# Layer norm and output product of the conformer half placed inside the long convolution of a two-layer hybrid model

**Trace summary.** One profiled execution on the slowest core, in us unless ns is written; L12 is line 12 of the kernel. 1 busy time (PEld: TensorE's weight loads), 2 busy tenths in 40 slices (PEclk: granted clock), 3 DMA queues, 4 the chain that ended last, 5 costly groups with the idle time before them and its releaser, 6 DMA issues. The chain is left out here.

```text
span 1532.8 us, 16122 instructions
## 1 busy us (share of the span) xinstructions
PE 1230.7 (80%) x6374; PEld 787.2 (51%) x6374; DVE 559.0 (36%) x1064; ACT 271.8 (18%) x510; POOL 198.0 (13%) x249
## 2 busy tenths in 40 slices
PE   6999898749739997872899968889897469988770
PEld 5785565525435554541688833344544445545440
DVE  2401476512221221114478970672522302211114
ACT  3001554401101111102221132011012011111101
POOL 1110021100031221113000020020000122221112
PEclk8999899869859999996799988999999579999996
DMA  8200106996168999984322200000290569999975
GB/s 263 87 15 1 17 13 230 323 306 257 48 247 322 417 418 418 419 349 164 127 70 82 101 0 0 0 1 1 80 377 0 226 243 413 418 417 418 418 261 186
DMA packets 72119, 312.31 MB, mean 204 GB/s; under 512 B 27528, under 2 KB 28040, under 8 KB 45352
## 3 DMA queue, kind: packets, MB, share of 16 engines
q1 hardware_dynamic: 57256, 276.80, 46.6%
q0 software_dynamic: 14464, 33.89, 6.1%
q10 hardware_dynamic: 320, 0.52, 0.1%
HBM read 299.97 MB, written 53.08 MB: 230 GB/s over the span
## 5 line engine op out<-in xcount | busy, mean ns | idle before, releaser
L595 PE MATMUL ps<-m_w,m_xgT 128*64 128x256 f32 x1056 | 251.2, 393 | 47.2 <-DMA m_w<-in_moe_w 42.5
L596 PE MATMUL ps<-m_w,m_xgT 128*64 128x256 f32 x1056 | 252.0, 394 | 0.0
L595 PEld LDWEIGHTS ps<-m_w,m_xgT 128*64 128x64 f32 x1056 | 147.0, 142 | 144.7 <-issue 86.1
L1661 PE MATMUL ps<-yT_c,c_w 128*128 128x264 f32 x640 | 146.8, 393 | 0.6 <-PEq L826 0.6
L596 PEld LDWEIGHTS ps<-m_w,m_xgT 128*64 128x64 f32 x1056 | 147.0, 142 | 0.0
L613 PE MATMUL ps<-m_w,m_hT 128*64 128x512 f32 x264 | 126.3, 601 | 16.9 <-issue 15.5
L1661 PEld LDWEIGHTS ps<-yT_c,c_w 128*128 128x128 f32 x640 | 123.8, 194 | 23.3 <-issue 1.5
L614 PE MATMUL ps<-m_w,m_hT 128*64 128x512 f32 x264 | 127.4, 605 | 0.0
L670 POOL DMA_INDIRECT ys_rows<-rows,m_y_rows x64 | 63.7, 996 | 369.1 <-DVE rows L643 363.7
L639 DVE COPY m_hT<-ps 128x128 f32<-128x128 f32 x66 | 19.2, 291 | 247.5 <-PE ps L605 247.5
L626 ACT ACTIVATE m_sg<-ps 64x256 f32<-64x256 f32 x66 | 24.8, 376 | 387.0 <-PE ps L596 387.0
(11 more groups left out here) (324 smaller groups left out, 1722.9 us busy)
## 6 DMA issues: line engine op xcount, KB each, us to landing
m_w<-in_moe_w SPq DMA_DIRECT2D x198, 1024.0 KB, 25.7
xs_rows<-in_zeros SPq DMA_DIRECT2D x24, 512.0 KB, 20.7
ys_rows<-in_zeros SPq DMA_DIRECT2D x24, 512.0 KB, 44.2
c_w<-in_wc SPq DMA_DIRECT2D x20, 512.0 KB, 3.5
a_w<-in_wa SPq DMA_DIRECT2D x13, 512.0 KB, 5.0
qkT<-in_a_w_out SPq DMA_DIRECT2D x8, 512.0 KB, 6.6
wo_c<-in_c_w_out SPq DMA_DIRECT2D x8, 512.0 KB, 6.5
h<-in_x SPq DMA_DIRECT2D x4, 512.0 KB, 7.2
```

Source lines behind the costliest of these rows:

```text
L595: pe.matmul(ps[C, bank, 0:HID], x[:, c, :], w1[r][:, c, :], start=c == 0, stop=c == KC - 1)
L596: last = pe.matmul(ps[UP, bank, 0:HID], x[:, c, :], w3[r][:, c, :], start=c == 0, stop=c == KC - 1)
L1661: last = pe.matmul(ps[:, 2 * s + n, 0:HT], wr[:, j % R, c, :], yT[:, c, n * HT:(n + 1) * HT], start=c == 0, stop=c == KC - 1)
```

**Timings so far.**

| what | value |
|---|---|
| median of 3 runs | 1535.33 us (1533.01 to 1536.9) |
| the profiled execution: own time, span | 1534.79 us, 1532.8 us |
| TensorE, VectorE, ScalarE busy | 1230.7, 559.0, 271.8 us |
| block of the long convolution | 892.4 to 1102.1 us |
| its filter stage, up to the first spectrum product | 892.4 to 923.3 us |
| layer norm and output block | 1102.4 to about 1196.7 us |
| mean granted TensorE clock | 0.902 |

**Computes.**

```python
def fft_long_conv(z, k_freq, bias):
    L = z.shape[1]
    zf = jnp.fft.rfft(z, n=2 * L, axis=1)
    y = jnp.fft.irfft(zf * k_freq[None], n=2 * L, axis=1)[:, :L]
    return y + z * bias

def hyena_conformer_mixer(y, w_in, ...):
    p = y @ w_in
    hy_in, cf_in = p[..., :(HY_ORDER + 1) * HY_WIDTH], p[..., (HY_ORDER + 1) * HY_WIDTH:]
    v, *gates = jnp.split(depthwise_conv(hy_in, short_w, short_b), HY_ORDER + 1, axis=-1)
    k_freq = jnp.fft.rfft(hyena_filters(T, ...), axis=0)
    z = v
    for o in range(HY_ORDER):                      # two orders
        z = gates[o] * fft_long_conv(z, k_freq[:, o], hy_bias[o])
    a, g = jnp.split(cf_in, 2, axis=-1)
    c = depthwise_conv(a * jax.nn.sigmoid(g), dw_w, dw_b)
    c = jax.nn.silu(layernorm(c, ln_g, ln_b))
    return jnp.concatenate([z, c], axis=-1) @ w_out

# per layer
h = h + mixer(rmsnorm(h, norm_mix[layer]))
h = h + hierarchical_moe(rmsnorm(h, norm_ffn[layer]), ...)
```

**Change tried.** The block of the long convolution now also loads the conformer weights, the gains and, after the last z spectrum, the z weights (into the `dft` table's place, and one chunk into `cc`). It makes the channel sums of `cc` first, the sums of the squares behind the first filter tile, and the output products of the conformer half behind the second and third filter product, in banks 6 and 7, each added to `h` by VectorE. The output block keeps the z products alone. `dft` is allocated in an outer scope. The semaphores of the first layer's attention are cleared and given back to make room.

```diff
-                s_tb, s_zb, ... , s_me = (sem(f"at_{n}") for n in (
+                s_tb, s_zb, ... , s_me = (scope.enter_context(nc.semaphore(f"at_{n}")) for n in (
...
+                clear(s_tb, s_zb, s_bias, s_sc, s_ng, s_ex, s_nm, s_tr, s_ta, s_td, s_pm, s_pv, s_me)
...
+            wo_hy = [dft[:, :, :, :].rearrange("p a b n -> p (a b n)")[:, k * D:(k + 1) * D] for k in range(HYC - 1)]
+            wo_hy.append(cc[:, :, :].rearrange("p c n -> p (c n)")[:, 0:D])
...
+                wo_cc = product[:, 0:2 * HYC, :].rearrange("p (k a) n -> p k (a n)", k=HYC)
+                spare = CD[:, :, :].rearrange("p a n -> p (a n)")
+                sq = spare[:, 0:HYC * T].rearrange("p (c n) -> p c n", c=HYC)
+                mu = spare[:, HYC * T:(HYC + 1) * T]
...
+                    @block.sync
+                    def _(sp):
+                        for k in range(HYC):
+                            sp.dma_start(wo_cc[:, k, :], A["c_w_out"][(HYC + k) * P:(HYC + k + 1) * P, :]).then_inc(s_wc, 16)
+                        sp.dma_start(lg[:, :, :], A["ln_gb"]).then_inc(s_lng, 16)
+                        sp.wait_ge(s_ab, 2 * FC)
+                        for k in range(HYC):
+                            sp.dma_start(wo_hy[k], A["c_w_out"][k * P:(k + 1) * P, :]).then_inc(s_wz, 16)
+
+                    def channel_sums(pe, x, done):
+                        for n in range(2):
+                            for c in range(HYC):
+                                last = pe.matmul(ps[:, 6 + n, 0:HT], ones[:, :], x[:, c, n * HT:(n + 1) * HT], start=c == 0, stop=c == HYC - 1)
+                        last.then_inc(done, 1)
+
+                    def conformer_out(pe, j):
+                        t, n = divmod(j, 2)
+                        if j >= 2:
+                            pe.wait_ge(s_cadd, j - 1)
+                        for k in range(HYC):
+                            last = pe.matmul(ps[:, 6 + n, :], cc[:, k, time_cols(t)], wo_cc[:, k, n * 512:(n + 1) * 512],
+                                             start=k == 0, stop=k == HYC - 1)
+                        last.then_inc(s_cjob, 1)
+
+                    def add_conformer(dve, j):
+                        t, n = divmod(j, 2)
+                        hh = h[:, t, n * 512:(n + 1) * 512]
+                        dve.wait_ge(s_cjob, j + 1)
+                        dve.tensor_tensor(hh, hh, ps[:, 6 + n, :], ALU.add).then_inc(s_cadd, 1)
...
                     @block.tensor
                     def _(pe):
+                        channel_sums(pe, cc, s_s1)
                         filters(pe, 0, 0)
                         turn_z(pe, 0)
-                        for t in range(1, FT):
-                            filters(pe, 0, t)
+                        pe.wait_ge(s_sq, 1)
+                        channel_sums(pe, sq, s_s2)
+                        filters(pe, 0, 1)
+                        pe.wait_ge(s_wc, 16 * HYC)
+                        pe.wait_ge(s_ms, 1)
+                        pe.wait_ge(s_out, HYC)
+                        for j in range(2):
+                            conformer_out(pe, j)
+                        filters(pe, 0, 2)
+                        for j in range(2, JOBS):
+                            conformer_out(pe, j)
                         pe.wait_ge(s_zero, 2)
                         pe.wait_ge(s_tables, 32)
+                        pe.wait_ge(s_cadd, JOBS)
                         filter_spectrum(pe, 0)
...
+                            if t == 1:
+                                act.wait_ge(s_ms, 1)
+                                act.activation(sq[:, 0, :], mu, ACT.Sqrt).then_inc(s_rt, 1)
+                                act.wait_ge(s_lng, 16)
+                                for c in range(HYC):
+                                    act.wait_ge(s_xc, c + 1)
+                                    act.activation(cc[:, c, :], cc[:, c, :], ACT.Silu, bias=lg[:, 1, c:c + 1],
+                                                   scale=lg[:, 0, c:c + 1]).then_inc(s_out, 1)
...
-                        for t in range(FT):
-                            fold_filters(dve, 0, t)
+                        dve.wait_ge(s_s1, 1)
+                        dve_chain.link(dve, dve.tensor_scalar(halves(mu), pair(3), 1.0 / HYW, None, ALU.mult))
+                        dve_chain.link(dve, dve.tensor_tensor(cc[:, :, :], cc[:, :, :], mu.unsqueeze(1).to_broadcast([P, HYC, T]), ALU.subtract))
+                        dve.tensor_tensor(sq[:, :, :], cc[:, :, :], cc[:, :, :], ALU.mult).then_inc(s_sq, 1)
+                        fold_filters(dve, 0, 0)
+                        dve.wait_ge(s_s2, 1)
+                        dve.tensor_scalar(halves(mu), pair(3), 1.0 / HYW, EPS, ALU.mult, ALU.add).then_inc(s_ms, 1)
+                        dve.wait_ge(s_rt, 1)
+                        dve_chain.link(dve, dve.reciprocal(mu, sq[:, 0, :]))
+                        for c in range(HYC):
+                            dve.tensor_tensor(cc[:, c, :], cc[:, c, :], mu, ALU.mult).then_inc(s_xc, 1)
+                        fold_filters(dve, 0, 1)
+                        for j in range(2):
+                            add_conformer(dve, j)
+                        fold_filters(dve, 0, 2)
+                        for j in range(2, JOBS):
+                            add_conformer(dve, j)
                         multiply_spectra(dve, 0)
...
                     @block.sync
                     def _(sp):
-                        for k in range(KC):
-                            sp.dma_start(wo[:, k, :], A["c_w_out"][k * P:(k + 1) * P, :]).then_inc(s_wz if k < HYC else s_wc, 16)
-                        sp.dma_start(lg[:, :, :], A["ln_gb"]).then_inc(s_ld, 16)
                         sp.dma_start(wr[:, :, :], A["router_w1"]).then_inc(s_router, 16)
...
                     @block.tensor
                     def _(pe):
-                        channel_sums(pe, cc, s_s1)
                         pe.wait_ge(s_wz, 16 * HYC)
-                        for j in range(3):
-                            product(pe, j, range(HYC))
-                        pe.wait_ge(s_sq, 1)
-                        channel_sums(pe, sq, s_s2)
-                        for j in range(3, 6):
-                            product(pe, j, range(HYC))
-                        pe.wait_ge(s_ms, 1)
-                        for j in range(6, JOBS):
-                            product(pe, j, range(HYC))
-                        pe.wait_ge(s_wc, 16 * HYC)
-                        pe.wait_ge(s_out, HYC)
                         pe.wait_ge(s_router, 16 * (len(router_loads) + 2))
                         for t in range(NT + 1):
                             if t < NT - 1:
                                 for j in (2 * t, 2 * t + 1):
-                                    product(pe, j, range(HYC, KC)).then_inc(s_job, 1)
+                                    n = j % 2
+                                    for k in range(HYC):
+                                        last = pe.matmul(ps[:, j, :], hy[:, k, time_cols(t)], wo_hy[k][:, n * 512:(n + 1) * 512],
+                                                         start=k == 0, stop=k == HYC - 1)
+                                    last.then_inc(s_job, 1)
...
                     @block.vector
                     def _(dve):
-                        dve.wait_ge(s_s1, 1)
...
-                            dve.tensor_tensor(cc[:, c, :], cc[:, c, :], mu[:, :], ALU.mult).then_inc(s_xc, 1)
                         for t in range(NT + 1):
...
                     @block.scalar
                     def _(act):
-                        act.wait_ge(s_ms, 1)
...
-                                           scale=lg[:, 0, c:c + 1]).then_inc(s_out, 1)
                         for t in range(NT + 1):
```

More of the change, by code:

```diff
@@ L1195, in build @@
                 ng, sm, rc = (al(f"at_{n}", [P, 72]) for n in ("ng", "sm", "rc"))
-                s_tb, s_zb, s_bias, s_sc, s_ng, s_ex, s_nm, s_tr, s_ta, s_td, s_pm, s_pv, s_me = (sem(f"at_{n}") for n in (
+                s_tb, s_zb, s_bias, s_sc, s_ng, s_ex, s_nm, s_tr, s_ta, s_td, s_pm, s_pv, s_me = (scope.enter_context(nc.semaphore(f"at_{n}")) for n in (
                     "table_loaded", "buffers_set", "bias_ready", "scores", "max_ready", "exps", "normalized", "turned",
@@ L1560, in build @@
             cc = al("cc", [P, HYC, T])
+            dft = al("dft", [P, 2, FT, FC * P])
             long = ExitStack()
@@ L1564, in build @@
             gates = rows[:, 0:2 * HYC * T].rearrange("p (c n) -> p c n", c=2 * HYC)
-            dft = al("dft", [P, 2, FT, FC * P])
             idft = al("idft", [P, 2 * FC, FL])
@@ L1755, in _ @@
                         dve.wait_ge(s_dw, CFK * HYC)
+            s_wz, s_wc, s_lng = sem("c5_z_w_loaded"), sem("c5_conformer_w_loaded"), sem("c4_gains_loaded")
+            s_s1, s_sq, s_s2, s_ms, s_rt, s_xc, s_out, s_cjob, s_cadd = (sem(f"c4_{n}") for n in (
+                "sums", "squares", "square_sums", "variance", "root", "scaled", "silu", "product", "added"))
```

(23 more changed lines are left out.)

**Outcome.** About level: a run takes 0.41% less time than it did.

The changed kernel takes 1532.13 us (median) against 1537.32 us of the kernel before, both timed side by side; the ratio is 0.9959, 95% interval 0.9947 to 0.9971. It is faster by about 5 us, or 0.4%. The profiled execution has a span of 1530.5 us, where that of before has 1532.8 us; the profiled execution of before (1534.79 us) was 2.5 us faster than the median of its kernel, that of the change (1532.52 us) was close to its own.

A forecast was written before the change was run, and what follows sets the result against it. It took a VectorE, ScalarE and GpSimd chain to bound the filter stage and TensorE the kernel after the convolution. Minus 33, plus 27 and plus 0.7 gave about minus 5 us: 1530 us, range 1522 to 1538.

The forecast's parts named there:

- the output block loses about 33 us: Behind the convolution: 38.5 us go, less some 3 us router-weight waiting and some 2.5 us low clock: minus 33 us.
- The router's wait: Start of the output block: waiting for the router weights, now first in the queue, costs some 3 us.
- The low clock behind it: Output block, after waiting for router weights: TensorE runs at low clock, costing some 2.5 us.
- the convolution block grows by 27 us: Filter stage: spectrum may start at about 950 us instead of 923.30; with the clock terms, plus 27 us.
- The work added to VectorE: Filter stage: mean, subtract, square, reciprocal and four scalings lengthen the vector chain by about 12 us.
- the silu was put at 918 us: Filter stage: the silu ends at about 918 us; then TensorE runs 64 products and the last 8 filter matmuls.
- The low clock behind the gap: Filter stage: TensorE's gap before 918 us should cost some 2.5 us at the low clock.
- 2.1 us given back at the spectrum: Start of the convolution's spectrum: its old low-clock start goes, saving 2.1 us.
- The strongest way to a slower kernel: Filter stage: clock stays low through all 64 moved products, adding about 27 us, 1557 us; chance of slower 0.15.
- The semaphore clears: The added clears of semaphores cost under 1 us.
- the shift passes through to the end: After the output block: the experts' first weights land well before they are read, so the time change reaches the end.
- The sum of minus 5 us: Whole kernel: minus 33, plus 27, plus 0.7, about minus 5 us.

The follow-up runs named there:

- second profile: The changed kernel unaltered, run once more beside three other kernels: ratio 0.9976 (0.9964 to 0.9988) to the kernel before.

**Why the prediction was right, and the one term it had too small.**

The main cause: the change takes 34 us off the output block and puts only some 30 to 31 us into the convolution block, because in the convolution's filter stage (from the block's start to the first spectrum product) TensorE had been standing while VectorE and GpSimd folded the filters, and the 64 matmuls of the moved conformer products now cover part of that. Before, TensorE stood 5.57 and 8.29 us there; in the changed kernel it stands 9.33 us for the norm's silu and only 0.98 us for the last folding. With every conformer product put in front of the third filter product, the same work without the folding beside it, TensorE stood 8.29 us again, the convolution block was some 7 us longer, and the kernel took 1.0028 times the time of before instead of 0.996 to 0.998. So the covered folding is worth more than the whole gain.

The parts, from kernels that took the change in steps:

- Loading the z weights at the end of the convolution takes 2.0 us off the output block (94.7 to 92.7 us) and costs nothing in front: the old wait of 2.09 us for these weights is gone. Alone it gave 0.9992 (0.9981 to 1.0003) of the time of before, so it is a part of the gain at most.
- The norm by itself gains nothing. Its sums, vector work and silu shorten the output block by a further 7.3 us (92.7 to 85.4) and lengthen the convolution block by 10.3 us (209.7 to 220.1), since there they lengthen the chain of VectorE that the filters wait for: TensorE stood 8.95 and 8.89 us in the filter stage. With early z weights and the norm moved the kernel stood at 0.9996 (0.9985 to 1.0008). The loss of 3.0 us is one of single profiles; the timings of the two kernels differ by 1.0 us, within their intervals.
- The products win. Moving them as well takes 24.8 us off the output block (85.4 to 60.6) and adds 20.3 to 21.0 us to the convolution block, though the 64 matmuls take 27.4 us at full clock wherever they stand. The output block does not lose the full 27.4 us because TensorE now waits there for the router's weights and starts behind that at the low clock. So 6 to 7 us were covered in the filter stage and some 2.6 us were given back, which leaves about 4 us; timed side by side, the kernel with the products moved as well was 3.4 us faster by the medians.

Point by point:

- That the output block loses about 33 us was right: it lost 34.0 us (94.7 to 60.6). The router's wait, put at 3 us, was 2.3 us. The low clock behind it, put at 2.5 us, was 2.3 us: the first six z matmuls took 5.01 us and the next six 2.74 us. With the router's weights loaded before the block ended, the output block was 2.3 us shorter still.
- That the convolution block grows by 27 us was the mis-sized term: it grew by 31.1 us (30.3 us in a second profile). The work added to VectorE was put at about 12 us and took 12.1 us. But the silu was put at 918 us, 26 us after the block's start, and the products behind it started 29.8 us after it (28.8 us in the second profile). Two costs have no term of their own in that sum. The first channel sums, on which the norm begins, run at the low clock: 6.47 and 5.49 us where 3.73 us is the time at full clock, and VectorE waits for them:

```profile
899.94 0.71 DVE L2065 TENSOR_SCALAR CD<-ps 128x528 f32<-128x528 f32 x1 [4.36 <-PE ps L1799]
```

  And ScalarE loads a table in front of the silu, 1.28 us, only when the silu's first input is there. Together that is 4.0 us in the first profile. The timeline of ScalarE in the changed kernel:

```profile
913.76 0.64 ACT L1966 ACTIVATE CD<-CD 128x528 f32<-128x528 f32 x1 [2.61 <-DVE CD L2070]
918.71 1.28 ACT L1970 ACT_TABLE_LOAD   x1 [4.30 <-DVE cc L2074]
920.00 2.98 ACT L1970 ACTIVATE cc<-cc,ln_gb 128x528 f32<-128x528 f32 x4
923.00 1.28 ACT L1962 ACT_TABLE_LOAD   x1
924.30 2.19 ACT L1962 ACTIVATE dec<-eld,neg_time 9x1024 f32<-9x1024 f32 x2
```

  ScalarE stood 4.30 us before that load, so there was room to hide it; no run tried that. The products wait for the silu (9.33 us idle, from 913.8 to 923.1 us), so the slow sums and the table load go straight to the start of the products. The Trainium skill, page "ScalarE: Activation LUTs", section "What ACT_TABLE_LOAD costs", puts one load at about 1283 ns, and the trace agrees with 1.28 us; it adds a drain for a total of about 2.66 us, of which these rows show nothing: the silu starts 1.29 us after its load began, and behind the silu the next load stands without a gap on either side.
- The low clock behind the gap was put at 2.5 us for the first products and the clock was then to be full, with 2.1 us given back at the spectrum: the first 16 matmuls of them took 8.57 us against 6.9 us at full clock, and the spectrum took 20.84 us against 23.14 us before. Both signs were right. The strongest way to a slower kernel, a low clock through all moved products, did not come: the granted clock was 1.00 from 932 to 957 us, through the last 48 of the 64 matmuls.
- The semaphore clears, put below 1 us, cannot be seen: the output products of the first layer, right behind them, start at 340.0 us in the changed kernel and at 341.5 us in the kernel before, and between 339.2 and 340.9 us in the other profiles.
- That the shift passes through to the end was right: from the routing to the end it takes 335.5 us against 335.8 us before.
- The sum of minus 5 us met the timed minus 5.2 us better than its terms deserve, and that is luck. The traces give minus 3.0 and minus 3.7 us for the two blocks, the two timings minus 5.2 and minus 3.5 us. The profiled execution of the kernel before was 2.5 us faster than its kernel's median of 1537.32 us, which accounts for the difference to the first timing; where in the kernel these 2.5 us lie is open. Its first products of the convolution ran at full clock in 3.67 us, where the same code behind the same gap took 6.44 us in a kernel that differs in where and when the z weights are loaded. That is not the place: both convolution blocks took the same time (210.0 and 209.7 us), since later groups of that block were slower in the kernel before.

**What to carry to other kernels.**

Work moved in front of a block's end pays only by the idle time that it covers where it arrives: list the gaps of the receiving stage on the engine that does the work, and place the moved work beside the chain that makes them, not before it. What the moved work itself waits for (here sums, reciprocal and silu on the other engines) lengthens that same chain, so each piece is judged alone: here the norm gained nothing (3 us lost by the traces, 1 us by the timings), and the products won about 4 us by the traces and 3.4 us by the timings. Look also at what the shortened block now starts with, since a small load that used to hide behind other work (144 KB of router weights) can become its first wait.

**What the runs showed of the hardware beyond that.**

The same gap of TensorE has no fixed price. Behind the 3.43 us gap at the convolution's start, the first 16 sums took 6.47 and 5.49 us in the two profiles of the changed kernel and 5.49, 6.57 and 6.85 us in three variants of it (3.73 us for as many at full clock). The first eight filter matmuls in their place took 3.67 us in the kernel before and 6.44 us in the one with early z weights. Behind a gap of 2.9 us later in the convolution, 48 matmuls of the second spectrum took 22.28 us in the kernel before, 20.87 us with early z weights and 22.50 us in the changed kernel (the rows in this order):

```profile
1020.63 22.28 PE L1818 MATMUL ps<-FS,dft 128*128 128x512 f32 x48 [2.90 <-POOL FS L1926]
...
1021.89 20.87 PE L1827 MATMUL ps<-FS,dft 128*128 128x512 f32 x48 [2.91 <-POOL FS L1935]
...
1052.47 22.50 PE L1860 MATMUL ps<-FS,dft 128*128 128x512 f32 x48 [2.91 <-POOL FS L1987]
```

Even a gap of 2.18 us, inside the output block, went by at a granted clock of 1.00 in the changed kernel (the next eight transposes 1.16 us), and one of 2.17 us was followed by 0.53 with the third filter behind all products (1.97 us):

```profile
1163.23 1.97 PE L186 MATMUL ps<-ident,rows 128*128 128x128 f32 x8 [2.17 <-DVE rows L176]
```

The Trainium skill, page "TensorE: Matmul & The Clock Gate", section "What's actually happening", calls the same kernel's number of slow matmuls variable from run to run. The two profiles of the changed kernel agree, with 6.47 and 5.49 us for the same sums; over all the kernels the price of the one 3.43 us gap was 0 to 3 us. A difference of 2 us between single profiles of such a kernel is therefore no evidence by itself.
